# The Newton step of the heads' norms: its square moved to ScalarE, the rest on VectorE in two schedule steps, later TensorE work a step later

**Trace summary.** One profiled execution on the slowest core, in us unless ns is written; L12 is line 12 of the kernel. 1 busy time (PEld: TensorE's weight loads), 2 busy tenths in 40 slices (PEclk: granted clock), 3 DMA queues, 4 the chain that ended last, 5 costly groups with the idle time before them and its releaser, 6 DMA issues.

```text
span 3162.5 us, 41700 instructions
## 1 busy us (share of the span) xinstructions
PE 3048.0 (96%) x16450; PEld 2649.8 (84%) x16450; DVE 2312.4 (73%) x3442; ACT 1684.1 (53%) x2533; POOL 466.6 (15%) x316
## 2 busy tenths in 40 slices
PE   7999898999999999989999899989999999999999
PEld 6888777888888887778777689989999998888887
DVE  4477666666666444557666579989998898999996
ACT  5454545444444344555445445569995555555554
POOL 1000000000000000000000000022223332765651
PEclk9999999999999999999999999999999999999999
DMA  5553344555555565545334556778889999999996
GB/s 186 189 164 122 114 146 154 186 186 186 187 186 187 193 193 182 167 154 187 120 127 140 181 166 210 249 257 297 289 290 337 356 360 351 398 391 388 385 398 232
DMA packets 198914, 726.65 MB, mean 230 GB/s; under 512 B 22208, under 2 KB 22336, under 8 KB 197952
## 3 DMA queue, kind: packets, MB, share of 16 engines
q1 hardware_dynamic: 160992, 585.44, 54.3%
q0 software_dynamic: 37360, 136.79, 11.8%
q10 hardware_dynamic: 368, 1.75, 0.2%
HBM read 719.24 MB, written 4.19 MB: 229 GB/s over the span
## 4 chain that ended last, share of the span: by engine, by line
PE 83%; DVE 9%; ACT 4%; DMA 3%; issue 1%; ACTq 0%; DVEq 0%
PE b L1965 82%; DVE wlo L1200 3%; DMA raw<-in_dn 2%; DVE ar L1197 2%; DVE ar L1189 2%; ACT ar L605 1%; ACT whi L609 1%; PE b L1973 1%; DVE hsb L1874 0%; DVE aa L1197 0%; DMA raw<-in_up 0%; ACT aa L605 0%; ACT oh L605 0%; DVE ar L1193 0%; ACT L612 0%
## 5 line engine op out<-in xcount | busy, mean ns | idle before, releaser
L1200 DVE TENSOR_TENSOR wlo<-raw,whi 128x1024 fp32r<-128x1024 f32 x1030 | 1250.7, 1222 | 528.2 <-ACT whi L609 525.7
L1965 PE MATMUL b<-aa,whi 128*128 128x512 f32 (+1 forms) x4896 | 1608.4, 386 | 6.1 <-DVE wlo L1200 6.0
L609 ACT ACTIVATE whi<-raw 128x1024 fp32r<-128x1024 f32 x1030 | 1074.1, 1054 | 646.6 <-DMA raw<-in_up 174.8
L1965 PE MATMUL b<-aa,wlo 128*128 128x256 f32 (+1 forms) x4896 | 1269.4, 269 | 0.0
L1965 PEld LDWEIGHTS b<-aa,whi 128*128 128x128 f32 x4896 | 907.8, 189 | 130.4 <-issue 9.4
L1965 PEld LDWEIGHTS b<-aa,wlo 128*128 128x128 f32 x4896 | 931.8, 191 | 20.3 <-issue 4.6
L1965 PE MATMUL b<-whi,aa 128*128 128x512 f32 x1152 | 369.1, 399 | 19.8 <-DVE aa L1200 15.7
L1965 PE MATMUL b<-whi,asb 128*128 128x512 f32 x1092 | 366.1, 389 | 1.8 <-DVE wlo L1200 1.0
L609 ACT ACTIVATE ar<-b 128x512 f32<-128x512 f32 (+4 forms) x193 | 92.5, 484 | 424.2 <-PE b L1965 413.1
L595 POOL DMA_INDIRECT aaf<-in_up,ex x128 | 267.3, 2088 | 162.0 <-DVE aaf L1197 158.6
L1965 PE MATMUL b<-wlo,asb 128*128 128x512 f32 x728 | 283.2, 389 | 0.0
(11 more groups left out here) (167 smaller groups left out, 2660.4 us busy)
## 6 DMA issues: line engine op xcount, KB each, us to landing
raw<-in_dn SPq DMA_DIRECT2D x256, 512.0 KB, 5.6
raw<-in_up SPq DMA_DIRECT2D x182, 512.0 KB, 7.0
raw<-in_wgu SPq DMA_DIRECT2D x176, 512.0 KB, 3.8
raw<-in_wdn SPq DMA_DIRECT2D x88, 512.0 KB, 4.0
raw<-in_w1fm SPq DMA_DIRECT2D x74, 512.0 KB, 4.0
raw<-in_w2fm SPq DMA_DIRECT2D x74, 512.0 KB, 3.8
raw<-in_wo SPq DMA_DIRECT2D x64, 512.0 KB, 3.8
hsb<-in_up SPq DMA_DIRECT2D x44, 512.0 KB, 7.4
```

The lines of the kernel that those rows point to most:

```text
L609: return e.activation(o, i, ACT.Copy)
L1200: return e.tensor_tensor(o, a, high.bitcast(F32), ALU.subtract)
L1965: return e.matmul(o, l, r, start=start, stop=stop)
```

**Timings so far.**

| quantity | value |
|---|---|
| time, median of 3 (lowest to highest) | 3158.14 us (3157.53 to 3168.7) |
| profiled execution, its own time | 3164.32 us |
| profiled execution, span | 3162.5 us |
| TensorE (matmul) busy | 3048.0 us, 96% of the span |
| VectorE busy | 2312.4 us, 73% |
| ScalarE busy | 1684.1 us, 53% |
| DMA, mean | 230 GB/s |
| chain that ended last | PE 83%, DVE 9%, ACT 4%, DMA 3% |

**Computes.**

```python
def rms_norm(x, gain):
    xf = x.astype(jnp.float32)
    inv = lax.rsqrt(jnp.mean(xf * xf, axis=-1, keepdims=True) + RMS_EPS)
    return (xf * inv).astype(x.dtype) * gain

q = rms_norm(q.reshape(b, s, SB_HEADS, SB_HEAD_DIM), sb_q_norm)
k = rms_norm(k.reshape(b, s, SB_HEADS, SB_HEAD_DIM), sb_k_norm)
```

**Patch.** ScalarE's part of the norm gets a third operation, the square of r into the scratch tile `w`; VectorE's part loses that product and keeps two operations. On VectorE the heads yield between those two and the scaling of queries and keys. The other engines' later parts of a head follow: the score product one step later, the transposes of the first block's heads two steps later than before, their output product three steps later. A head of the first block has 15 yields on each engine where it had 12; a head of the second has 13 where it had 12. Semaphore counts are adapted.

```diff
 # scalar engine
-            def rs_rows(o, mean, wait, a, n, scale=1.0):
+            def rs_rows(o, w, mean, wait, a, n, scale=1.0):
                 e.wait_ge(s_k, 8)
                 e.wait_ge(*wait)
                 act(o, mean, ACT.Ln, bias=eps, scale=scale).then_inc(a, 1)
-                e.wait_ge(a, n)
+                e.wait_ge(a, n + 1)
                 act(o, o, ACT.Exp, scale=-0.5).then_inc(a, 1)
+                e.wait_ge(a, n + 2)
+                act(w, o, ACT.Square).then_inc(a, 1)
...
 # scalar engine, head of the first block
-                rs_rows(SQb[n], B[5 + n], (p, 4 * r + 1), a, 7 * r + 2)
-                yield
-                yield
-                yield
-                yield
-                yield
-                e.wait_ge(v, 11 * r + 8)
+                rs_rows(SQb[n], LW[n][:, 0:512], B[5 + n], (p, 4 * r + 1), a, 8 * r + 1)
+                yield
+                yield
+                yield
+                yield
+                yield
+                yield
+                e.wait_ge(v, 10 * r + 7)
                 act(lg[:, 0:128], lg[:, 0:128], ACT.Exp, bias=c[:, 0:1], acc=c[:, 2:3]).then_inc(a, 1)
                 act(lg[:, 128:384], lg[:, 128:384], ACT.Exp, bias=c[:, 1:2], acc=c[:, 3:4]).then_inc(a, 1)
                 yield
                 yield
                 yield
+                yield
                 e.wait_ge(p, 4 * r + 3)
                 cp(wt, B[5 + n][:, 0:384]).then_inc(a, 1)
+                yield
                 yield
                 yield
                 e.wait_ge(p, 4 * r + 4)
...
 # vector engine
             def rs_rows(o, w, mean, wait, v, n):
                 e.wait_ge(*wait)
-                tt(w, o, o, ALU.mult).then_inc(v, 1)
+                stt(w, mean, EPS, w, ALU.add, ALU.mult).then_inc(v, 1)
                 e.wait_ge(v, n + 1)
-                stt(w, mean, EPS, w, ALU.add, ALU.mult).then_inc(v, 1)
-                e.wait_ge(v, n + 2)
                 stt(o, w, 3.0, o, ALU.subtract, ALU.mult).then_inc(v, 1)
...
 # vector engine, head of the first block (the head of the second likewise)
-                rs_rows(SQb[n], LW[n][:, 0:512], b, (a, 7 * r + 3), v, 11 * r)
-                e.wait_ge(v, 11 * r + 3)
+                rs_rows(SQb[n], LW[n][:, 0:512], b, (a, 8 * r + 4), v, 10 * r)
+                yield
+                e.wait_ge(v, 10 * r + 2)
                 for j in range(2):
...
                 ts(lg[:, 128:384], lg[:, 128:384], c[:, 5:6], None, ALU.mult).then_inc(v, 1)
+                yield
+                yield
                 yield
                 yield
                 yield
...
 # tensor engine, head of the first block
-                means(b, [SQb[n]], (a, 7 * r + 1), p)
-                yield
-                yield
-                yield
-                yield
-                e.wait_ge(v, 11 * r + 5)
+                means(b, [SQb[n]], (a, 8 * r + 1), p)
+                yield
+                yield
+                yield
+                yield
+                yield
+                e.wait_ge(v, 10 * r + 4)
...
                 yield
                 yield
                 yield
-                e.wait_ge(v, 11 * r + 11)
+                yield
+                e.wait_ge(v, 10 * r + 10)
                 for i in range(3):
                     last = tr(b[:, i * 128:(i + 1) * 128], lg[:, i * 128:(i + 1) * 128])
                 last.then_inc(p, 1)
                 yield
                 yield
+                yield
                 vo = 512 + hd * 128
-                e.wait_ge(a, 7 * r + 6)
+                e.wait_ge(a, 8 * r + 7)
                 av_T(b, V1[:, 0, vo:vo + 128], V1[:, 1, vo:vo + 128], wt).then_inc(p, 1)
...
 # tensor engine, head of the second block: one yield more before the score product
```

More of the change, by code:

```diff
@@ L458, in out1_done @@
             if q < 4:
-                return h_v, 65 + 5 * (q // 2)
-            return e_a[(q - 4) % NB], 7 * ((q - 4) // NB + 1)
+                return h_v, 64 + 4 * (q // 2)
+            return e_a[(q - 4) % NB], 8 * ((q - 4) // NB + 1)
         def out2_done(q):
             if q < 8:
-                return o_v, 5 + q
-            return y_v[(q - 8) // 4], 4 + (q - 8) % 4
+                return o_v, 4 + q
+            return y_v[(q - 8) // 4], 3 + (q - 8) % 4
         order1, order2 = list(range(16)), list(range(8, 16)) + list(range(8))
@@ L754, in hgrn @@
                     yield
-                    rs_rows(EX[:, hp * 512:hp * 512 + 512], B[3], (h_p, 20 + hp), h_a, 23 + 3 * hp)
+                    rs_rows(EX[:, hp * 512:hp * 512 + 512], X[1][:, hp * 512:hp * 512 + 512], B[3], (h_p, 20 + hp), h_a, 22 + 4 * hp)
                     yield
@@ L941, in gnorm @@
                 yield
-                rs_rows(XB[:, 4 * g, :], B[2 + g][:, 0:256], (y_p[g], 1), y_a[g], 5)
+                rs_rows(XB[:, 4 * g, :], XB[:, 4 * g + 1, :], B[2 + g][:, 0:256], (y_p[g], 1), y_a[g], 4)
                 yield
@@ L988, in sb_head @@
                 yield
-                rs_rows(SQ2[n], b, (p, 4 * r + 1), a, 8 * r + 2)
+                rs_rows(SQ2[n], SL[n][:, 0:512], b, (p, 4 * r + 1), a, 9 * r + 1)
                 yield
@@ L993, in sb_head @@
                 yield
-                e.wait_ge(v, 9 * r + 6)
+                yield
+                e.wait_ge(v, 8 * r + 5)
                 act(lt, b[:, 0:384], ACT.Abs).then_inc(a, 1)
-                e.wait_ge(a, 8 * r + 4)
+                e.wait_ge(a, 9 * r + 5)
                 act(lt, lt, ACT.Exp, scale=-1.0).then_inc(a, 1)
-                e.wait_ge(a, 8 * r + 5)
+                e.wait_ge(a, 9 * r + 6)
                 act(lt, lt, ACT.Ln, bias=1.0).then_inc(a, 1)
@@ L1003, in sb_head @@
                 yield
-                e.wait_ge(v, 9 * r + 9)
+                e.wait_ge(v, 8 * r + 8)
                 act(lm, lm, ACT.Exp).then_inc(a, 1)
@@ L1016, in stick @@
                 for g in range(2):
-                    e.wait_ge(y_v[g], 7)
+                    e.wait_ge(y_v[g], 6)
                 for i in range(8):
-                    e.wait_ge(b_a[i % NB], 8 * (i // NB + 1))
+                    e.wait_ge(b_a[i % NB], 9 * (i // NB + 1))
                     act(XB[:, i, :], OUT2[i], ACT.Square).then_inc(o_a, 1)
@@ L1022, in stick @@
                 yield
-                rs_rows(XB[:, 1, :], B[5][:, 0:256], (o_p, 1), o_a, 9, 0.125)
+                rs_rows(XB[:, 1, :], XB[:, 2, :], B[5][:, 0:256], (o_p, 1), o_a, 8, 0.125)
                 yield
@@ L1357, in hgrn @@
                 for hp in range(2):
-                    n = 60 + 5 * hp
+                    n = 60 + 4 * hp
                     yield
@@ L1364, in hgrn @@
                     o = EX[:, hp * 512:hp * 512 + 512]
-                    rs_rows(o, X[1][:, hp * 512:hp * 512 + 512], B[3], (h_a, 24 + 3 * hp), h_v, n)
+                    rs_rows(o, X[1][:, hp * 512:hp * 512 + 512], B[3], (h_a, 25 + 4 * hp), h_v, n)
+                    yield
+                    e.wait_ge(h_v, n + 2)
+                    stt(HO[hp], HO[hp], col("hgrn"), o, ALU.mult, ALU.mult).then_inc(h_v, 1)
                     e.wait_ge(h_v, n + 3)
-                    stt(HO[hp], HO[hp], col("hgrn"), o, ALU.mult, ALU.mult).then_inc(h_v, 1)
-                    e.wait_ge(h_v, n + 4)
                     stt(HO[hp], HO[hp], -0.5, Gs[:, hp * 512:hp * 512 + 512], ALU.mult, ALU.mult).then_inc(h_v, 1)
@@ L1406, in head @@
                     stt(lg, DIST, SLOPES[hd - 6], b[:, 0:384], ALU.mult, ALU.add).then_inc(v, 1)
-                e.wait_ge(v, 11 * r + 6)
+                e.wait_ge(v, 10 * r + 5)
                 e.tensor_reduce(c[:, 0:1], lg[:, 0:128], AX.X, ALU.max, negate=True).then_inc(v, 1)
@@ L1411, in head @@
                 yield
-                e.wait_ge(a, 7 * r + 5)
+                e.wait_ge(a, 8 * r + 6)
                 e.reciprocal(c[:, 4:6], c[:, 2:4]).then_inc(v, 1)
-                e.wait_ge(v, 11 * r + 9)
+                e.wait_ge(v, 10 * r + 8)
                 ts(lg[:, 0:128], lg[:, 0:128], c[:, 4:5], None, ALU.mult).then_inc(v, 1)
                 ts(lg[:, 128:384], lg[:, 128:384], c[:, 5:6], None, ALU.mult).then_inc(v, 1)
+                yield
+                yield
                 yield
@@ L1556, in gnorm @@
                 o = XB[:, 4 * g, :]
-                rs_rows(o, XB[:, 4 * g + 1, :], B[2 + g][:, 0:256], (y_a[g], 6), y_v[g], 0)
-                e.wait_ge(y_v[g], 3)
+                rs_rows(o, XB[:, 4 * g + 1, :], B[2 + g][:, 0:256], (y_a[g], 7), y_v[g], 0)
+                e.wait_ge(y_v[g], 2)
                 for i in range(4):
@@ L1628, in sb_head @@
                 yield
-                rs_rows(SQ2[n], SL[n][:, 0:512], b, (a, 8 * r + 3), v, 9 * r)
-                e.wait_ge(v, 9 * r + 3)
+                rs_rows(SQ2[n], SL[n][:, 0:512], b, (a, 9 * r + 4), v, 8 * r)
+                yield
+                e.wait_ge(v, 8 * r + 2)
                 for j in range(2):
@@ L1640, in sb_head @@
                 yield
-                e.wait_ge(a, 8 * r + 6)
```

(31 more changed lines are left out.)

**Effect.** New time over old: 0.9919, so faster.

The changed kernel took 3136.14 us (median; 3134.67 to 3136.94) where the kernel before took 3160.01 us: the ratio over all their executions is 0.9919 (of the medians 0.9924), with a 95% interval from 0.9899 to 0.9939. That is 23.9 us less, outside the forecast range. It rests on four executions of each; in the larger sets beside the experiments the kernel before took 3155.2 to 3157.6 us, and against those the change would be worth 19 to 21 us. The profiled executions differ by a little more, 3162.5 against 3134.0 us of span, since the one of before lay above its median.

A forecast was written before the change was run, and what follows sets the result against it. TensorE was taken to set the pace, idle some 32 us, mostly waiting for VectorE. The terms -7 - 2 + 3 + 1 = -5 us gave 3153 us, with a range of 3140 to 3165 us.

The forecast's parts named there:

- The square off VectorE costs and brings nothing by itself off the path: Head norms: VectorE loses 0.69 us per head, some 15 us; ScalarE gains about 0.63 us each; off the path, no cost.
- The waits ahead of the transposes shrink by 7 us: First block's heads: transposes two steps behind VectorE's softmax scaling instead of one; 7 of 10.0 us of waits go.
- A head holds its slot 16 steps instead of 13: Last heads end some 12 steps later, in the output projection: some 3 us without weights, 1 us more at HGRN2 norm.
- In the second block only VectorE's relief helps, 2 us: Second block: distance from producer to consumer stays, so only the shorter VectorE work helps, perhaps 2 us.
- The strongest way to the other side: Output projection: longer heads pile up, gaps double, 9 us more against 3 gained, about 3164 us; no separate chance given.

**Why the prediction was wrong.**

The prediction was 3153 us, within half a per cent of before; measured were 3136.1 against 3160.0 us (ratio 0.9919).

**The main cause.** TensorE no longer waits for the softmax scaling of the first block's heads (9.4 us before, none after, in the projections), and in that stretch it no longer works at half clock (14.3 us before, none after, worth about 7 us). The waits had come from the way the steps of different tasks met. Before, VectorE had the HGRN2 output norm and a head's norm in one step (365.97 to 372.6 us without a pause) right ahead of an older head's softmax scaling, and TensorE stood still 3.98 us for that head's transposes; the norm's other half, itself started late, stood ahead of the second large wait, 4.06 us. With a head of 16 steps instead of 13 the steps meet otherwise. An empty step at the end of every head of both blocks, with no operation changed and none farther from its producer, took the kernel from 3155.2 to 3137.5 us by itself; the heads of the first block shifted once by two steps, without being longer, took it from 3157.6 to 3146.1 us. The first of these shows that a longer head alone can bring most of what the whole change brought (23.9 us); the second shows that meeting otherwise is enough for part of it. In the profiles the first block's stretches account for 17.1 of the 28.5 us and the second block for 10.5 us, whose cause was not followed up. How much is a thinner spread of the heads' work stays open. So does which of two things acts in the changed kernel: there the transposes of the projections also begin 6.0 to 9.0 us after the end of the scaling (0.1 to 2.4 us before), more than the two large waits were long. That distance is not needed, but no run has it without longer heads.

Point by point:

- *The square off VectorE costs and brings nothing by itself off the path.* Right: the square moved alone gave 3152.75 against 3155.28 us, ratio 0.9992 with 1 in its interval.
- *The waits ahead of the transposes shrink by 7 us.* The direction was right and the size too small: 9.4 us in the projections went to none. The prediction's reason, that two steps instead of one now lie between scaling and transposes, is not needed: with the square moved and the norm split but the transposes one step behind the scaling as before, 0.8 us was left.
- *The clock.* This is the term that was left out. The prediction read the mean clock of 0.95 and 0.92 beside the gaps and gave it no price. In the projections the clock was halved for 18.4 us before, with TensorE at work in 14.3 of them, and for 1.3 us after, with no work in them. That is worth about 7 us, beside 9.5 us of idle time (14.45 to 4.93 us). It is one profile of each kernel, and that of before took 3164.3 us, above its median.
- *A head holds its slot 16 steps instead of 13, and the last heads end late: 3 us, and 1 us for the HGRN2 norm.* This is the step that failed: the longer hold was booked as a cost alone, and a hold longer by one empty step brought 17.6 us by itself. The cost came at about the forecast size, but mostly not as steps without weights: the output projection's stretch grew from 125.2 to 128.7 us, of which 3.1 us is TensorE busy, with the 20 matmuls that moved in, and 0.4 us idle. Its first wait, for the HGRN2 output, grew from 3.9 to 4.8 us, which fits the 1 us. The price of further steps shows against shorter heads: with 14 steps that stretch takes 120.9 to 121.8 us in four kernels, with 16 steps 128.5 and 128.7. The square and the split without the later transposes, with 14 steps, gave 3132.3 against 3155.3 us, a ratio (0.9924) like the full change's (0.9919): no gain of the two further steps is seen in sum.
- *In the second block only VectorE's relief helps, 2 us.* That step failed too: the stretch fell from 348.1 to 337.6 us, although producer and consumer stand no farther apart. The size is rough: kernels that leave this block as before showed 342.1 to 348.4 us in their profiles, and those with the split of the norm 337.6 to 341.6 us: the middles of the two groups lie about 7 us apart, their nearest members 0.5 us. The move of the square alone left it at 348.9 us; with the empty step it was 344.8 us. The split with its longer head is the likely part, not shown; its mechanism in this block was not followed up.
- *The strongest way to the other side, a pile-up of longer heads in the output projection,* came in part (that stretch 3.5 us longer, its idle time 0.4 us) and was outweighed.

**What to carry to other kernels.**

Where several generators share a schedule of steps, how many steps one of them takes decides which operations of different tasks meet on an engine; before moving or splitting an operation, try an empty step at the end of a task, or shift one task once, and look at what stands ahead of the waits. A change that also lengthens a task needs that control, or the gain is put down to the wrong part. Price a wait of TensorE with the clock behind it, not by its length alone, and count waits to the end of the stretch: shifting the heads by one step cut the waits for the scaling from 9.4 to 2.7 us, but the wait behind them grew from 3.9 to 9.5 us, and the kernel was no faster (ratio 1.0009).

**What the runs showed of the hardware that was not expected.**

A wait of TensorE cost more than its own length, in a kernel that keeps it busy 96% of the time: at the end of a gap of 3.98 us the clock fell from 1.00 to half and three transposes took 0.90 us instead of 0.49, and from 394 us, at the end of the next gap, of 4.06 us, the mean granted clock over ten microseconds was 0.54. The long gaps were not the only places: 10.2 of the 18.4 us at half clock came behind waits of 0.36 and 0.70 us and the small matmuls of a head that followed them; why the clock fell there is open. With the waits gone the mean clock of the projections rose from 0.96 to 1.00.
